# Laying out the large SBUF buffers of a two-block transformer kernel anew

## What was changed

`arena` is given out first, behind a gap that brings it to a multiple of 1024 bytes where it isn't at one. Behind it come the weights' nine buffers, `x_res` and `xT_parts`, whose sizes are all multiples of 1024 bytes, and then the small buffers. Sizes, instructions, their order and their waits are the same. Arithmetic, DMAs and semaphores are untouched.

```diff
+        def aligned(size):
+            gap = -(-(-nc.sbuf_base // 32) * 32) % size
+            if gap:
+                sb("gap", [P, gap // 4])
+
+        aligned(1024)
+        ARENA = 94 * 1024
+        arena = sb("arena", [P, ARENA // 4])
+        base = nc.sbuf_base - ARENA
         raw = [sb(f"raw{s}", [P, UNIT]) for s in range(SLOTS)]
         wh = [sb(f"w_high{s}", [P, UNIT], F32R) for s in range(SLOTS)]
         wl = [sb(f"w_low{s}", [P, UNIT], F32R) for s in range(SLOTS)]
@@ -173,9 +182,6 @@
         rat = sb("inv_att", [P, ATT_HEADS, TT]); lat = sb("sum_att", [P, ATT_HEADS, TT]); nma = sb("neg_max_att", [P, TT])
 
 
-        ARENA = 94 * 1024
-        arena = sb("arena", [P, ARENA // 4])
-        base = nc.sbuf_base - ARENA
 
         def over(name, shape, kib, dt=F32):
```

## The program it belongs to

```python
def reference(x, ...):
    x = first_block(x, ...)      # DEPTH = 2
    return second_block(x, ...)  # DEPTH = 2

def second_block(x, ...):
    for l in range(DEPTH):
        x = x + 0.5 * swiglu_2(rmsnorm(x, ffn1_norm[l]), ffn1_w_in[l], ffn1_w_out[l])
        h = rmsnorm(x, mix_norm[l])
        hq, hf, hi, hg, aq, ak, av, ga, gb = jnp.split(h @ w_in[l], split_idx, axis=-1)
        ...  # a chunked linear scan, and windowed attentions in three dilations
        merged = jax.nn.sigmoid(ga) * y_a + jax.nn.sigmoid(gb) * y_b
        x = x + merged @ w_out[l]
        x = x + 0.5 * swiglu_2(rmsnorm(x, ffn2_norm[l]), ffn2_w_in[l], ffn2_w_out[l])
    return x

def swiglu_2(h, w_in, w_out):
    a, b = jnp.split(h @ w_in, 2, axis=-1)
    return (jax.nn.silu(a) * b) @ w_out
```

## Baseline

| what | value |
|---|---|
| median of 3 runs | 2763.64 us (2763.22 to 2763.91) |
| profiled execution, its own time | 2763.22 us |
| its span in the trace | 2761.4 us |
| PE busy (matmul) | 2752.6 us, 14396 instructions |
| PEld busy (weight load) | 2335.8 us |
| DVE busy | 1981.9 us |
| ACT busy | 1452.0 us |
| granted TensorE clock, whole span | 1.00 of full speed |
| DMA | 481.92 MB, mean 175 GB/s |

### One profiled run, no edit

One profiled execution on the slowest core, in us unless ns is written; L12 is line 12 of the kernel. 1 busy time (PEld: TensorE's weight loads), 2 busy tenths in 40 slices (PEclk: granted clock), 3 DMA queues, 4 the chain that ended last, 5 costly groups with the idle time before them and its releaser, 6 DMA issues.

```text
span 2761.4 us, 39492 instructions
## 1 busy us (share of the span) xinstructions
PE 2752.6 (100%) x14396; PEld 2335.8 (85%) x14396; DVE 1981.9 (72%) x2588; ACT 1452.0 (53%) x2050; POOL 159.8 (6%) x97
## 2 busy tenths in 40 slices
PE   9999999999999999999999999999999999999999
PEld 8888888888888888888888888888888888888887
DVE  6776857777776756777776779567777767976676
ACT  5456655445446555545445657554454465665543
POOL 0000000000000000000000221000000012210000
PEclk9999999999999999999999999999999999999999
DMA  6555444655555445555655444445555654444553
GB/s 231 186 195 180 133 161 163 199 194 182 194 201 171 136 155 177 178 184 184 193 191 209 153 137 153 152 159 192 184 181 189 217 183 138 138 168 138 179 189 134
DMA packets 315282, 481.92 MB, mean 175 GB/s; under 512 B 15393, under 2 KB 196129, under 8 KB 314913
## 3 DMA queue, kind: packets, MB, share of 16 engines
q1 hardware_dynamic: 314880, 480.30, 52.5%
q10 hardware_dynamic: 288, 0.07, 0.0%
HBM read 479.26 MB, written 1.05 MB: 174 GB/s over the span
## 4 chain that ended last, share of the span: by engine, by line
PE 92%; DVE 5%; ACT 2%; POOL 1%; issue 0%; DMA 0%; DVEq 0%; ACTq 0%; POOLq 0%
PE bank L353 46%; PE bank L548 21%; PE bank L551 11%; PE bank L458 4%; PE bank L1578 2%; PE bank L890 2%; DVE w_low L325 1%; PE bank L910 1%; PE bank L372 1%; PE bank L1645 0%; POOL w_low L341 0%; POOL w_low L344 0%; DVE x_res L819 0%; PE bank L1611 0%; ACT w_high L320 0%
## 5 line engine op out<-in xcount | busy, mean ns | idle before, releaser
L325 DVE TENSOR_TENSOR w_low<-raw,w_high 128x2048 fp32r<-128x2048 f32 x435 | 1011.5, 2326 | 270.4 <-ACT w_high L320 270.1
L320 ACT ACTIVATE w_high<-raw 128x2048 fp32r<-128x2048 f32 x435 | 830.8, 1911 | 530.2 <-PE bank L353 264.3
L353 PE MATMUL bank<-w_high,xT_parts 128*128 128x512 f32 x2304 | 746.7, 396 | 1.5 <-DVE w_low L325 1.5
L548 PE MATMUL bank<-xT_parts,w_high 128*128 128x512 f32 x2560 | 699.4, 395 | 0.0
L353 PEld LDWEIGHTS bank<-w_high,xT_parts 128*128 128x128 f32 x2304 | 432.8, 188 | 90.9 <-issue 2.6
L548 PEld LDWEIGHTS bank<-xT_parts,w_high 128*128 128x128 f32 x2560 | 443.2, 188 | 65.4
L353 PE MATMUL bank<-w_low,xT_parts 128*128 128x512 f32 x1152 | 448.4, 389 | 0.0
L551 PEld LDWEIGHTS bank<-xT_parts,w_low 128*128 128x128 f32 x2560 | 391.8, 189 | 54.4
L551 PE MATMUL bank<-xT_parts,w_low 128*128 128x256 f32 x2560 | 406.3, 280 | 0.0
L632 ACT ACTIVATE siluT<-gateT 128x256 f32<-128x256 f32 x160 | 66.8, 418 | 390.7 <-DVE gateT L691 390.3
L353 PEld LDWEIGHTS bank<-w_low,xT_parts 128*128 128x128 f32 x1152 | 216.8, 188 | 42.4
(11 more groups left out here) (296 smaller groups left out, 2921.5 us busy)
## 6 DMA issues: line engine op xcount, KB each, us to landing
raw<-in_w_in SPq DMA_DIRECT2D x288, 512.0 KB, 4.6
raw<-in_ffn_w_in SPq DMA_DIRECT2D x176, 512.0 KB, 4.6
raw<-in_ffn_wd SPq DMA_DIRECT2D x88, 512.0 KB, 4.1
raw<-in_ffn_w_out SPq DMA_DIRECT2D x88, 512.0 KB, 4.1
raw<-in_ffn_wg SPq DMA_DIRECT2D x86, 512.0 KB, 4.0
raw<-in_ffn_wu SPq DMA_DIRECT2D x86, 512.0 KB, 4.9
raw<-in_w_out SPq DMA_DIRECT2D x32, 512.0 KB, 4.3
raw<-in_w_branch_a SPq DMA_DIRECT2D x16, 512.0 KB, 4.3
```

The costliest lines, as they stand in the source:

```text
L320: nc.scalar.activation(wh[slot][:], raw[slot][:], ACT.Copy).then_inc(high_done[slot], 1)
L325: nc.vector.tensor_tensor(wl[slot][:], raw[slot][:], wh[slot][:].bitcast(F32), ALU.subtract).then_inc(low_done[slot], 1)
L353: mm = pe.matmul(o[:, 0:n], x[:, rows], w[slot][:, col + j * n:col + (j + 1) * n], start=start and first, stop=stop and last)
L548: pe.matmul(bank[:], wh[s][:, w], xhl[:, kt, :, :], start=kt == 0, stop=False, skip_group_check=True)
```

## Measured

The kernel needs nearly the same time, 0.45% less.

The changed kernel takes 2751.38 us (median of 5 runs, 2751.05 to 2751.54) against 2763.72 us before (2763.22 to 2764.73), a ratio of 0.9955 with a 95% interval of 0.9941 to 0.9968.

What follows compares the result with a forecast made beforehand. The prediction took TensorE to bound the kernel from end to end and summed 2763.6 + 0 - 0 us to a forecast of 2763.5 us, 8 times in 10 within 2756 and 2769 us.

Steps and rivals of the forecast that it cites:

- TensorE bounds the kernel: Whole kernel: TensorE's matmuls are busy for 2752.6 of 2761.4 us, so their number times their spacing gives the time.
- the clock and the waits don't count: TensorE: the granted clock is full throughout, and it waits only 1.5 us, in two waits, for the weights' split.
- the addresses don't set the pace: Matmul spacing: buffer addresses have no effect, 0 us; a better address could take away some 116 us at most.
- its term in the sum: What moved addresses change in the matmuls' time, entered as 0 in 2763.6 + 0 - 0 us.
- one stretch of a mixer: Twelve 512-column matmuls from 1003.36 to 1006.08 us, 227 ns each, against 213 ns for 512 columns alone.
- the arena's matmuls take as long as the others: Products with stationary side from arena take 395 ns a matmul, those from xT_parts 396, taken to speak against an address effect.
- the buffers keep their distances: Moving side: it comes from buffers of 8 or 16 KiB in both layouts, each at the same distance from its neighbours.

## Looking back

### Why the prediction was wrong

**The outcome and its main cause.** The kernel became 12.3 us faster because arena, the 94 KiB buffer out of which TensorE loads the stationary operands of many matmuls, came to lie at a multiple of 1024 bytes from the weights' buffers, which TensorE streams past them as moving operands; before it was 32 bytes short of that. At the old distance these 512-column matmuls started 233 ns apart, at the new one they settle at 227 ns. The 1,920 matmuls of the feed-forwards' down projections, whose stationary tiles are hT_high and hT_low, give 8.9 us of it, and 576 of the mixers' output projections 3.0 us. A gap of 32 bytes ahead of arena in the old layout gave the same time, 2751.43 us. In the old order with the weights, x_res and xT_parts moved by 96 bytes and arena by 128, nothing large lay at a multiple of 64 bytes, but the distances were multiples of 1024 again, and the kernel took 2751.44 us. In the new layout, moving only the two hT tiles off again by 32 bytes cost 7.9 us, 2759.25 us.

**That TensorE bounds the kernel: right.** The time fell by 12.3 us, the span by 12.1, and the summed distances between the starts of the matmuls by 12.1. The work of VectorE and ScalarE stayed the same to 1 us.

**That the clock and the waits don't count: right.** The granted clock is full in both kernels, and TensorE waits 1.5 us for the weights' split in both.

**That the addresses don't set the pace: wrong, and this is the step that failed.** The forecast named the possibility, argued it away by a comparison of two rows, and put its term in the sum at 0; it measured 12.3 us. It took the spacing from one stretch of a mixer, 227 ns, for that of all 512-column matmuls. In that stretch the stationary side is xT_parts, the activations turned for the products, whose distance to the weights was good already. In the down projections of the same trace the spacing was 233 ns, and the forecast never looked there. The up stage, the feed-forward's first product, had 233 ns for its 512-column matmuls too, but at a good distance, and it kept them (232.6 ns before, 232.4 after): there they take turns with 256-column ones. So a spacing of 233 ns alone does not prove a bad address.

**That the arena's matmuls take as long as the others, 395 against 396 ns: a misread row.** The forecast concluded from these two means that no address matters. The record's length is modelled and holds the pipeline; a mean over 2,304 of them also holds some up to 586 ns. The page itself had the cleaner pair: `w_low` with xT_parts had a mean of 389 ns, `w_low` with hT_high one of 395. The view of a tile has count, then minimum, median and maximum length in ns, and the first and last start in us. Its medians say it plainly, 389 for both kinds with xT_parts and 394 and 396 with hT_high before the change; after it, those of hT_high are 389 as well:

```profile
L353 PE MATMUL bank<-w_high,xT_parts x2304: 387/389/586, 209.4 to 2571.7; 128*128 128x512 f32 x192
L353 PE MATMUL bank<-w_low,xT_parts x1152: 387/389/397, 209.6 to 2571.4; 128*128 128x512 f32 x192
```

```profile
L353 PE MATMUL bank<-w_high,hT_high x640: 392/394/397, 33.7 to 2754.1; 128*128 128x512 f32 x160
L353 PE MATMUL bank<-w_low,hT_high x640: 393/396/397, 34.2 to 2754.6; 128*128 128x512 f32 x160
```

```profile
L359 PE MATMUL bank<-w_high,hT_high x640: 389/389/398, 33.7 to 2742.1; 128*128 128x512 f32 x160
L359 PE MATMUL bank<-w_low,hT_high x640: 387/389/397, 34.1 to 2742.6; 128*128 128x512 f32 x160
```

Of these, the first two fences are of the kernel before, the third of the changed one.

**That the buffers keep their distances: wrong where it mattered.** The weights' buffers do keep them among each other. The forecast didn't ask for the distance between arena and the weights. Modulo 256 bytes, the weights, x_res and xT_parts kept their distances to one another, and arena alone changed its distance to them, from 224 to 0.

**The size that a right reading gives.** 2,496 such matmuls (1,920 and 576) times 6 ns would be 15 us. In a down projection of 24 the first nine gain only 1.3 ns each (232.9 to 231.6 on average; they follow the up stage, the products of the feed-forward that come ahead of it). So the 1,920 gained 4.6 ns each, and the 576 of the mixers 5.2: 11.9 us together.

**What was tried and fell.** That the order of the buffers matters (the gap of 32 bytes in the old order gave all), that a multiple of 1024 is needed for a buffer's own start, that a buffer's own start must be a multiple of 64 (in the old order a 96-byte gap put arena on one and gave 2763.97 us), and that the new order by itself brings the gain (with arena alone at a distance of 160 past a multiple of 1024 it took 2765.63 us).

### What to carry to other kernels

Where TensorE is busy from end to end, compare the distance from start to start of equal matmuls by the tile that is stationary; a group that is some 6 ns slower than others of its shape is a hint at the addresses, if both stand in plain runs of that shape (in the up stage, where two shapes take turns, it was 232 to 234 ns in every layout tried). Then look at the distance between the stationary tile and the moving one: here 0 and 256 past a multiple of 1024 bytes were good, and 32 short, 64, 128 or 160 past were not. Here small buffers of odd sizes ahead of a large one had spoiled it, and one gap of 32 bytes cured it.

### What the runs showed of the hardware

With the same instructions, the spacing of the down projections' 512-column matmuls at the full clock of 2.4 GHz depended on the distance modulo 256 bytes between the stationary and the moving operand. The table has the time and the spacing in a down projection of 24 matmuls, from the first start to the last, divided by 23 (the median over the 72 such units). Of the good distances, one was 256 past a multiple of 1024, the others multiples of 1024:

| distance of arena to weights, mod 256 | kernel | time, us | spacing, ns |
|---|---|---|---|
| 224 (32 short) | before | 2763.6 | 233.2 |
| 224 for the two hT tiles, 0 for the rest | changed, hT moved by 32 | 2759.3 | 233.2 |
| 0 | changed; gap of 32; weights moved by 96, arena by 128 | 2751.4 | 228.7 |
| 0 | gap of 288 | 2751.2 | 228.7 |
| 64 | gap of 96 | 2764.0 | 233.0 |
| 128 | gap of 160 | 2761.1 | 232.3 |
| 160 | arena alone off, new order | 2765.6 | 233.1 |

The other engines' writes into the weights' buffers don't explain it. From the tenth matmul of such a unit on, the mean distance in the changed kernel was 226.7 ns while ScalarE was writing w_high, 226.7 while VectorE was writing w_low, and 226.7 while neither split ran. In the kernel before it was 233.2, 233.1 and just over 234 ns, so the slow state doesn't need those writes either.

The Trainium skill, "TensorE: Matmul & The Clock Gate", section "Step-by-step: what each phase is for", says that TensorE has two independent read ports into SBUF and that loading the next weights doesn't take read bandwidth from the running matmul. The measurement differs: with the place of the loaded hT tiles alone moved by 32 bytes, the matmuls started further apart and the kernel took 7.9 us more. The measurement decides, though it doesn't tell how the load and the stream disturb each other.

The Trainium skill, "SBUF — State Buffer", section "Specifications (TRN2)", speaks of lines of 16 bytes. By that, a contiguous tile that starts at any multiple of 32 bytes touches the same number of lines. The run with all large buffers 32 past a multiple of 64 agrees, 2751.44 us.

A second thing is what comes ahead of a run of equal matmuls. After the alternating 512- and 256-column matmuls of the up stage, the first nine of a down projection run at 224 to 236 ns by their medians even at a good distance, and only then at 227. With xT_parts moved by 32 bytes against the weights, which changes the up stage's operands and not those of the down projection, they settled from the sixth on (median spacing of a unit 227.7 ns in place of 228.7). At a bad distance the slower pattern goes on to the end of the unit; in the kernel before it is the same to 1 ns in all 72 units from the fourth matmul on. Why the two reads disturb each other, and where the 14 ns come from by which even the good state's 227 ns exceed 512 ticks of a 2.4 GHz clock (213 ns), no run here shows. A distance of 32 past a multiple of 256, tried with xT_parts as the stationary side, cost 5.0 ns a matmul; 96 and 192 past one were not tried.
